# Sums over channels in four column groups with one more product, and recurrent heads' roots in two row groups

**Profile.** How to read it: one execution, slowest core, us unless ns; L and a number is a source line. 1 busy time by engine, 2 the same in 40 slices (tenths; PEclk the granted TensorE clock), 3 DMA queues, 4 the chain that set the end, 5 groups by cost and what they waited for, 6 DMA issues and landing times.

```text
span 2014.4 us, 31629 instructions
## 1 busy us (share of the span) xinstructions
PE 1978.8 (98%) x13534; PEld 1812.5 (90%) x13534; DVE 1506.5 (75%) x1996; ACT 1020.5 (51%) x1404; POOL 0.2 (0%) x4
## 2 busy tenths in 40 slices
PE   7999999999999999999999999999999999999999
PEld 7999899889998888999988899998988899989887
DVE  5577675868878777788888567999756659999564
ACT  4474755464444343444444474545654655455742
POOL 0000000000000000000000000000000000000000
PEclk9999999999999999999999999999999999999999
DMA  7443334957888989888889634543355445444353
GB/s 253 162 154 123 130 139 154 351 178 267 322 329 333 340 340 342 313 314 326 318 348 342 232 131 164 188 163 131 132 183 188 148 170 185 147 147 147 141 195 125
DMA packets 63995, 442.83 MB, mean 220 GB/s; under 512 B 7248, under 2 KB 7536, under 8 KB 12400
## 3 DMA queue, kind: packets, MB, share of 16 engines
q1 hardware_dynamic: 61776, 433.90, 58.5%
q10 hardware_dynamic: 2080, 6.92, 1.0%
HBM read 438.68 MB, written 2.11 MB: 219 GB/s over the span
## 4 chain that ended last, share of the span: by engine, by line
PE 87%; DVE 10%; ACT 2%; issue 1%; DMA 0%; ACTq 0%; DVEq 0%
PE PS L528 16%; PE PS L529 16%; PE PS L530 16%; PE PS L476 11%; PE PS L475 11%; PE PS L474 11%; PE PS L466 6%; DVE UG L1315 3%; DVE WL L961 3%; PE PS L561 1%; ACT WH L1735 1%; DVE RAW L970 0%; DMA X<-in_x 0%; DVE Y L1003 0%; PE PS L808 0%
## 5 line engine op out<-in xcount | busy, mean ns | idle before, releaser
L961 DVE TENSOR_TENSOR WL<-RAW,WH 128x1024 fp32r<-128x1024 f32 (+1 forms) x636 | 763.2, 1208 | 420.9 <-ACT WH L1735 419.4
L1735 ACT ACTIVATE WH<-RAW 128x1024 fp32r<-128x1024 f32 (+1 forms) x636 | 659.4, 1047 | 785.8 <-PE PS L530 441.7
L528 PE MATMUL PS<-HTh,WH 128*128 128x256 f32 x2928 | 841.5, 287 | 4.2 <-DVE HTl L957 2.6
L529 PE MATMUL PS<-HTl,WH 128*128 128x256 f32 x2928 | 829.6, 283 | 0.0
L530 PE MATMUL PS<-HTh,WL 128*128 128x256 f32 x2928 | 829.5, 283 | 0.0
L528 PEld LDWEIGHTS PS<-HTh,WH 128*128 128x128 f32 x2928 | 560.9, 192 | 17.8 <-issue 14.2
L529 PEld LDWEIGHTS PS<-HTl,WH 128*128 128x128 f32 x2928 | 561.2, 192 | 0.6
L530 PEld LDWEIGHTS PS<-HTh,WL 128*128 128x128 f32 x2928 | 560.8, 192 | 0.0
L970 DVE SCALAR_TENSOR_TENSOR RAW<-RAW,CB 128x2048 f32<-128x2048 f32 x96 | 219.3, 2285 | 0.0
L476 PE MATMUL PS<-WH,Ul 128*128 128x512 f32 x512 | 201.7, 394 | 0.0
L475 PE MATMUL PS<-WL,Uh 128*128 128x512 f32 x512 | 200.7, 392 | 0.0
(11 more groups left out here) (282 smaller groups left out, 1707.3 us busy)
## 6 DMA issues: line engine op xcount, KB each, us to landing
RAW<-in_w_in SPq DMA_DIRECT2D x112, 1024.0 KB, 4.8
RAW<-in_ada_w SPq DMA_DIRECT2D x96, 1024.0 KB, 6.1
RAW<-in_w_up SPq DMA_DIRECT2D x64, 1024.0 KB, 5.4
RAW<-in_w_down SPq DMA_DIRECT2D x64, 1024.0 KB, 6.3
RAW<-in_w_out SPq DMA_DIRECT2D x48, 1024.0 KB, 4.8
RAW<-in_w_pw SPq DMA_DIRECT2D x8, 1024.0 KB, 4.8
RAW<-in_w_in SPq DMA_DIRECT2D x8, 768.0 KB, 4.1
RAW<-in_w_q_up SPq DMA_DIRECT2D x6, 1024.0 KB, 4.7
```

What stands on the lines that cost most here:

```text
L528: e.matmul(out, sh, ah, start=first and i % 2 == 0, stop=False, skip_group_check=True)
L529: e.matmul(out, sh, al, start=False, stop=False, skip_group_check=True)
L961: e.tensor_tensor(m[f"WL{j % NHL}"][:, 0:nk * w], m[f"RAW{i % NRAW}"][:, k0 * w:(k0 + nk) * w], m[f"WH{j % NHL}"][:, 0:nk * w].bitcast(F32 ...
L1735: e.activation(m[f"WH{j % NHL}"][:, 0:nk * w], m[f"RAW{i % NRAW}"][:, k0 * w:(k0 + nk) * w], ACT.Copy).then_inc(signals["high"], 1)
```

**Timings so far.**

| what | value |
|---|---|
| median of 3 executions | 2014.14 us (2013.62 to 2017.81) |
| profiled execution, its own time | 2016.5 us |
| span of the profile | 2014.4 us |
| granted TensorE clock, mean | 0.998 of full speed |
| busy: PE, PE weight load, DVE, ACT | 98%, 90%, 75%, 51% of the span |
| chain that ended last | PE 87%, DVE 10%, ACT 2%, issue 1% |
| DMA | mean 220 GB/s |

**Computes.**

```python
# first block
attn = rmsnorm(sliding_window_attention(...), attn_out_gain)        # mean over 1024 channels, once
o = o * lax.rsqrt(jnp.mean(o * o, axis=-1, keepdims=True) + EPS) * norm_gain   # 8 recurrent heads of 128
mixed = concatenate([attn, rnn * gate]) @ w_out
x = x + rmsnorm(mixed); x = x + rmsnorm(relu(rmsnorm(x) @ w_up) ** 2 @ w_down)
# second block, for each of 2 layers
h = rms_norm(x, norm_g) * (1 + scale) + shift
z = h @ w_in                      # latents, gates, convolution input
attn = causal_block_attention(...)                                   # 8 heads
u = causal_depthwise_conv(u_val * sigmoid(u_gate))                   # 31 taps
u = silu(layer_norm(u, conv_ln_g, conv_ln_b))                        # two means over 1024 channels
y = concatenate([attn * silu(gate), (u @ w_pw + b_pw) * silu(conv_gate)]) @ w_out
x = x + gate * y
```

**Change tried.** A helper `spread_sum` writes the eight products of a sum with 128x32 of the ones instead of 128x128, tile i to the partitions 32*(i % 4) to 32*(i % 4) + 31 of the bank, so that four partial sums lie in four column groups of the array. ScalarE copies the 128x256 of partial sums to SBUF, and one more product with the 128x128 ones adds the parts (each is there 32 times, so the later scale is divided by 32). That is done for the attention norm once and for both sums of the channel norm in each of the two layers. It adds a copy on ScalarE and two steps to the attention strand, and two steps to the channel norm: its second sum is issued at step 6 instead of 5, its root is taken at step 9 instead of 7, and its last output is written at step 14 instead of 12. The sums of four recurrent heads go to two column groups (partitions 0, 1 and 32, 33) instead of four rows of one group, and the spreading of the roots takes 32 rows from two row groups, the two banks by turns.

```diff
@@ -64,7 +64,6 @@
             rot[base + 32 + i, base + i] = -1.0
             rot[base + i, base + 32 + i] = 1.0
     out["rot"] = rot
-    out["hot"] = np.repeat(np.arange(15)[None, :] == 7, 128, 0) * 1.0
     out["hot2"] = np.repeat(np.arange(33)[None, :] == 1, 128, 0) * 1.0
     hotr = np.zeros((128, 32))
     hotr[:64, 0] = 1.0
...
@@ -535,6 +534,15 @@
         if n.pair >= 2:
             free[2 * n.pair] = free[2 * n.pair + 1] = n.taken
 
+    def spread_sum(b, of, ready=None):
+
+        for i in range(8):
+            if ready:
+                pe.wait_ge(*ready(i))
+            at = 32 * (i % 4)
+            op = mm(b, 0, 256, ones[:, 0:32], of(i), i < 4, i >= 4, slice(at, at + 32))
+        return op
+
     def keep_warm(n):
 
 
@@ -621,9 +629,13 @@
         b = small()
         pe.wait_ge("cn", 16)
         pe.wait_ge("att_sq", 1)
-        for i in range(8):
-            op = mm(b, 0, 256, ones, S[:, i, 0:256], i == 0, i == 7)
-        op.then_inc(signals["att_ss"], 1)
+        spread_sum(b, lambda i: S[:, i, 0:256]).then_inc(signals["att_ss"], 1)
+        free[b] = ("att_part", 1)
+        yield
+        yield
+        b = small()
+        pe.wait_ge("att_part", 1)
+        mm(b, 0, 256, ones, m["MXB"][:, :], True, True).then_inc(signals["att_ss"], 1)
         free[b] = ("att_root", 1)
         yield
         yield
@@ -686,19 +698,23 @@
                     b = small()
                     pe.wait_ge("cn", 16)
                     pe.wait_ge("r_sq", 4 * hh + 4)
-                    for i in range(4):
-                        op = mm(b, 0, 256, cn("hot")[:, 7 - i:11 - i], SR[:, 4 * hh + i, :], i == 0, i == 3,
-                                slice(0, 4))
+                    for r in range(2):
+                        for i in range(2):
+                            op = mm(b, 0, 256, cn("hot2")[:, 1 - r:33 - r], SR[:, 4 * hh + 2 * i + r, :], r == 0, r == 1,
+                                    slice(32 * i, 32 * i + 32))
                     op.then_inc(signals["r_ss"], 1)
                     free[b] = ("r_root", hh + 1)
-                for i in range(0, 4, 2) if n == 5 else ():
-                    b = small()
+                if n == 5:
+                    pair = [small(), small()]
                     pe.wait_ge("r_ms", hh + 1)
                     for k in range(2):
-                        op = mm(b, 256 * k, 256 * k + 256, ident[0:4, i + k:i + k + 1].broadcast_to([4, 128]),
-                                HS[0:4, :], k == 0, k == 1)
-                    op.then_inc(signals["r_wide"], 1)
-                    free[b] = ("r_unit", 2 * hh + i // 2 + 1)
+                        for i, b in enumerate(pair):
+                            at = 32 * i
+                            op = mm(b, 256 * k, 256 * k + 256, ident[at:at + 32, at + k:at + k + 1].broadcast_to([32, 128]),
+                                    HS[at:at + 32, :], k == 0, k == 1)
+                            if k:
+                                op.then_inc(signals["r_wide"], 1)
+                                free[b] = ("r_unit", 2 * hh + i + 1)
                 yield
         for hh in range(2):
             while ("late", hh) not in flags:
@@ -823,21 +839,27 @@
         UG, UV = m["UG"], m["UV"]
         while any(strand in course.strands for strand in taps):
             yield
-        for n in range(13):
+        for n in range(15):
             if n == 0:
                 b = small()
                 pe.wait_ge("taps0", 124 * L + 124)
                 pe.wait_ge("taps1", 124 * L + 124)
-                for i in range(8):
-                    op = mm(b, 0, 256, ones, UG[:, i, :], i == 0, i == 7)
-                op.then_inc(signals["n_sum"], 1)
+                spread_sum(b, lambda i: UG[:, i, :]).then_inc(signals["n_sum"], 1)
+                free[b] = ("n_part", 2 * L + 1)
+            if n == 2:
+                b = small()
+                pe.wait_ge("n_part", 2 * L + 1)
+                mm(b, 0, 256, ones, m["R2"][:, :], True, True).then_inc(signals["n_sum"], 1)
                 free[b] = ("n_mean", L + 1)
-            if n == 5:
+            if n == 6:
                 b = small()
-                for i in range(8):
-                    pe.wait_ge("n_sq", 4 * L + i // 2 + 1)
-                    op = mm(b, 0, 256, ones, UV[:, i, 0:256], i == 0, i == 7)
-                op.then_inc(signals["n_ss"], 1)
+                spread_sum(b, lambda i: UV[:, i, 0:256], lambda i: ("n_sq", 4 * L + i // 2 + 1)).then_inc(
+                    signals["n_ss"], 1)
+                free[b] = ("n_part", 2 * L + 2)
+            if n == 8:
+                b = small()
+                pe.wait_ge("n_part", 2 * L + 2)
+                mm(b, 0, 256, ones, m["MXB"][:, :], True, True).then_inc(signals["n_ss"], 1)
                 free[b] = ("n_root", L + 1)
             yield
 
@@ -1087,6 +1109,9 @@
         yield
         course.small_bank()
         yield
+        yield
+        course.small_bank()
+        yield
         dve.wait_ge("att_root", 1)
         e.reciprocal(RB[:, :], RB[:, :]).then_inc(signals["att_ms"], 1)
         yield
@@ -1220,7 +1245,7 @@
                     course.small_bank()
                 if n == 4:
                     dve.wait_ge("r_root", hh + 1)
-                    e.reciprocal(HS[0:4, :], HS[0:4, :]).then_inc(signals["r_ms"], 1)
+                    e.reciprocal(HS[0:64, :], HS[0:64, :]).then_inc(signals["r_ms"], 1)
                 if n == 5:
                     wide = [small(), small()]
                 if n == 6:
@@ -1449,23 +1474,23 @@
         UG, MU, RV = m["UG"], m["R2"], MXB
         while any(strand in course.strands for strand in taps):
             yield
-        for n in range(13):
-            if n in (0, 5):
+        for n in range(15):
+            if n in (0, 2, 6, 8):
                 b = small()
-            if n == 2:
-                dve.wait_ge("n_sum", L + 1)
-                e.tensor_scalar(MU[:, :], b[:, 0:256], 1.0 / 1024, None, ALU.mult).then_inc(signals["n_mean"], 1)
+            if n == 3:
+                dve.wait_ge("n_sum", 2 * L + 2)
+                e.tensor_scalar(MU[:, :], b[:, 0:256], 1.0 / (32 * 1024), None, ALU.mult).then_inc(signals["n_mean"], 1)
                 dve.wait_ge("n_mean", L + 1)
-            for f in range(4 * n - 8, 4 * n - 4, 2) if n in (2, 3) else ():
+            for f in range(4 * n - 12, 4 * n - 8, 2) if n in (3, 4) else ():
                 tt("n_sub", UG[:, f:f + 2, :], UG[:, f:f + 2, :], bc_tok(MU[:, :], 2), ALU.subtract)
-            if n == 7:
+            if n == 9:
                 dve.wait_ge("n_root", L + 1)
                 e.reciprocal(RV[:, :], RV[:, :]).then_inc(signals["n_ms"], 1)
                 dve.wait_ge("n_ms", L + 1)
-            for f in range(4 * n - 28, 4 * n - 24, 2) if n in (7, 8) else ():
+            for f in range(4 * n - 36, 4 * n - 32, 2) if n in (9, 10) else ():
                 tt("n_scale", UG[:, f:f + 2, :], UG[:, f:f + 2, :], bc_tok(RV[:, :], 2), ALU.mult)
-            if n >= 9:
-                f = 2 * n - 18
+            if n >= 11:
+                f = 2 * n - 22
                 dve.wait_ge("p_h", 8 * L + f // 2 + 1)
                 tt("p_l", HTl[:, 8 + f:10 + f, :], UG[:, f:f + 2, :], HTh[:, 8 + f:10 + f, :].bitcast(F32),
                    ALU.subtract)
@@ -1828,7 +1853,12 @@
         b = small()
         yield
         act.wait_ge("att_ss", 1)
-        e.activation(MXB[:, :], b[:, 0:256], ACT.Sqrt, scale=1.0 / 1024.0, bias=EPS_COL).then_inc(
+        e.activation(MXB[:, :], b[:, 0:256], ACT.Copy).then_inc(signals["att_part"], 1)
+        yield
+        b = small()
+        yield
+        act.wait_ge("att_ss", 2)
+        e.activation(MXB[:, :], b[:, 0:256], ACT.Sqrt, scale=1.0 / (32 * 1024.0), bias=EPS_COL).then_inc(
             signals["att_root"], 1)
         yield
 
@@ -1911,7 +1941,7 @@
                 if n == 4:
                     act.wait_ge("r_ss", hh + 1)
                     act.wait_ge("r_wide", 2 * hh)
-                    e.activation(HS[0:4, :], b[0:4, 0:256], ACT.Sqrt, scale=1.0 / 128.0, bias=EPS_COL[0:4, :]).then_inc(
+                    e.activation(HS[0:64, :], b[0:64, 0:256], ACT.Sqrt, scale=1.0 / 128.0, bias=EPS_COL[0:64, :]).then_inc(
                         signals["r_root"], 1)
                 if n == 5:
                     course.small_bank()
@@ -2076,21 +2106,26 @@
         UG, UV = m["UG"], m["UV"]
         while any(strand in course.strands for strand in taps):
             yield
-        for n in range(13):
-            if n == 0:
-                course.small_bank()
-            if n == 5:
+        for n in range(15):
+            if n == 1:
+                act.wait_ge("n_sum", 2 * L + 1)
+                act.wait_ge("l_h", 2 * L + 2)
+                e.activation(m["R2"][:, :], b[:, 0:256], ACT.Copy).then_inc(signals["n_part"], 1)
+            if n == 7:
+                act.wait_ge("n_ss", 2 * L + 1)
+                act.wait_ge("n_scale", 4 * L)
+                act.wait_ge("rope_t", 2)
```

(19 more changed lines are left out.)

**Effect.** Change in run time: -0.28%.

The changed kernel takes 2009.45 us (median of 13, 2007.74 to 2012.94), the kernel before in the same comparison 2015.83 us (13, 2011.80 to 2019.83). The ratio is 0.9972, with a 95% interval of 0.9963 to 0.998: 0.28% faster, about 5.6 us (4.0 to 7.5 by the interval; the two medians differ by 6.4), where 14.6 us had been forecast.

A forecast was written before the change was run, and what follows sets the result against it. The prediction took TensorE to bound the kernel where the change acts; shorter sums and root spreading save 12.6 us together, plus 1 us credited in each layer, 14.6 us forecast, giving 1999.5 us, range 1996 to 2005.

The forecast's parts named there:

- TensorE bounds the kernel, and small products add their time to the end: Where the change acts, TensorE is 87% of the chain of waits; small products stand between weight products without idle time.
- Eight products in four column groups take 1.1 us instead of 3.62: Norm sums on TensorE: products to four different column groups run side by side, about 1.1 us instead of 3.62.
- The added product costs 0.43 us and 0.2 us around it; each sum saves 1.85 us, 9.3 in all: Five norm sums: after the added product's 0.43 us and some 0.2 us interruption, each saves about 1.85 us, 9.3 in all.
- Heads' sums and roots save 0.8 and 0.86 us, twice: Recurrent heads: sums fall by about 0.8 us each, spreading the roots from two row groups saves 0.86 us, both twice.
- Two later steps of the channel norm give back 1 us in each layer: Channel norm's root two steps later: its reciprocal no longer stands ahead of OL but ahead of splits; 1 us credited per layer.
- The copies of the parts have a step's time to land, so they are hidden: Copies of partial sums: a step's time to land should hide them, so no cost was counted.
- The strongest case on the other side: TensorE waits 5 us for five copies, the pointwise product's input comes 11.2 us late, the old wait stays: 2018 us.
- the silent step: Unstated assumption that nothing but the named products changes; it had no term in the sum.

**Why the prediction was wrong.**

**The main cause.** The change made the kernel 0.28% faster, about 5.6 us, where 14.6 us were forecast, because two costs took back much of what it gained. The larger is a shift of addresses. The diff removes 15 columns of a constant, 60 bytes in each partition; as each tile starts at a multiple of 32 bytes, every tile behind the constants moves down by 32 bytes, among them Uh and Ul (the high and the low part of the MLP's inner activations), which TensorE loads as weights in the down projection. Its 1,536 products then start every 0.233 us instead of 0.229 us, 6.6 us in all, with the granted clock at 1.00 in both. With the columns kept, unused, the changed kernel took a ratio of 0.9944 to the kernel before instead of 0.9972; with nothing but the shift made in the kernel before, that one became slower, ratio 1.0039 (1.0026 to 1.0053); and with a pad of 32 bytes ahead of Uh and Ul alone the changed kernel took 0.9942. The second cost is a new wait of 3.6 us in the first block: the attention norm's root and reciprocal come later and stand in front of the recurrence's tile FR, for which TensorE then waits. With the attention norm's sum alone undone that wait was gone and the ratio was 0.9952. With the columns kept and the attention norm's sum undone, the kernel took 1999.33 us, ratio 0.9921.

Point by point:

- *TensorE bounds the kernel, and small products add their time to the end.* Right: it is 89% of the chain in the profile after, and each shortened sum brings the next weight product forward by as much.
- *Eight products in four column groups take 1.1 us instead of 3.62.* Right, 1.07 us in the trace. By the Trainium skill (TensorEngine Tiling (Array Packing), Overview), tiles of 32 columns give up to 4 times; the trace agrees, 3.62 to 1.07 us, 3.4 times.
- *The added product costs 0.43 us and 0.2 us around it; each sum saves 1.85 us, 9.3 in all.* Right, slightly high: by the starts of the products behind them each of the five sums netted about 1.8 us (the attention sum 2.3 less and 0.45 more for the added product; the other four net the same to 0.1 us), 9.1 us in all.
- *Heads' sums and roots save 0.8 and 0.86 us, twice.* Right: 0.83 us for each sum and 0.86 us for each pair of roots in the starts of the products behind them, 3.4 us in all.
- *Two later steps of the channel norm give back 1 us in each layer.* The direction was right, the size too small. The wait of 2.4 us for OL, the low part of the attention output that the output projection reads, vanished entirely in both layers, and the products behind it start 2.6 us earlier each time. TensorE has no wait for a split behind it in the changed kernel. The delay alone, put into the kernel before, took 0.29% off (ratio 0.9971, 0.9962 to 0.9981), with both waits gone. The term should have been the two waits whole, 4.9 us (5.2 by the starts of the products), and not 2. That the four weight buffers are what covers the splits now standing behind the reciprocal is likely, but was not tried.
- *The copies of the parts have a step's time to land, so they are hidden.* The copies themselves were: the first ran at 265.86 us, right behind its sum, and TensorE has no wait for a part anywhere. What the step missed is that the root, too, came two steps later, and for the attention norm only the channel norm's shift had been looked at. There the later root fell behind ScalarE's store and a table load (1.07 and 1.28 us; in the kernel before the load ran while the sum was still under way, and the store came after the root), so the reciprocal began at 277.20 instead of 270.30 us, and VectorE's 5.0 us of norm work stood ahead of the recurrence's last levels. TensorE waited 3.6 us for them. With the attention sum as before, that wait was gone and the ratio was 0.9952 instead of 0.9972, and with the constant kept as well 0.9921 instead of 0.9944. The order of work behind this is read from the timelines; no run moved the two steps of this norm alone. The strongest case on the other side had named waits for the copies of parts and a late input of the pointwise product, not this one; neither of the two showed.
- *That nothing but the named products changes.* This was the silent step, and it failed by the largest amount, 6.6 us: the line of the diff that removed a constant had no term in the sum, and its shift of Uh and Ul slowed 1,536 products that the diff doesn't touch.

The sum with measured terms, from the starts of the products in the two profiles: 9.1 us less for the sums, 3.4 for the heads, 5.2 for the waits on OL; 6.6 more for the shifted operands, 3.8 for the new wait, and 1.5 for a stretch of half clock right behind it. The changed kernel's profile has one more such stretch, at 1,756 us (1.6 us), and lacks one that the kernel before has at 304 us (1.5 us less). Together that is 5.7 us less, where the ratio says 5.6. The spans of the two profiles differ by 6.4 us (2014.4 and 2008.0): before any changed line acts, the changed kernel's profile is already 1.2 us ahead, and some smaller differences, such as a wait for Y of 1.6 instead of 0.9 us, partly cancel that. So the agreement is good to about a microsecond and no better.

**What to carry to other kernels.**

Read every line of a diff that changes the size of a tile as a change of all addresses behind it, and compare the spacing of products that the diff doesn't touch; it may pay to pin the operands of the longest stage with a pad before anything else is tuned. When a step is added to a chain that runs beside the main work, look in the profile at what the engine in order does next to the moved instruction: a delay can free an operand that was waiting behind it (4.9 us gained here by two empty steps) or hold one up (3.6 us lost).

**What the runs showed of the hardware.**

- **32 bytes of address change the pace of TensorE.** In the built programs Uh begins at byte 159,296 of each partition in the kernel before, a multiple of 64, and at 159,264 in the changed one, a multiple of 32 only; Ul lies 32,768 bytes behind it. (The tiles ahead of Uh fill 158,144 and 158,112 bytes; 1,152 bytes that the program sets aside come first.) The moving operands WH and WL (the halves of the weights) didn't move. The first pass took 175.55 to 175.56 us in every profiled kernel with the first place and 178.97 us in every one with the second, whatever else differed, four kernels besides the first and two besides the changed one. By the Trainium skill (SBUF — State Buffer, Operand start alignment) a float32 operand must start at a multiple of 4 bytes, so both places are legal; they differ in time alone. It isn't a rule for all operands: the products with AH and AL, 512 columns wide too, start every 0.233 us at either place, those with HTh and HTl, which never moved, every 0.227 us, and those with OH and OL went from 0.232 to 0.234 us. What in the pairing of addresses decides was not tried and stays open.
- **The clock fell at the new wait.** At the end of the wait for FR (a tile of the recurrence) and behind it the kernel after shows (us, PE busy, granted clock, DMA share, GB/s)

```profile
284.00:287.00 3.00, 0.14 (x1) 1.00 0.00 0
287.00:288.00 1.00, 1.00 (x10) 1.00 0.00 0
288.00:289.00 1.00, 1.00 (x8) 0.57 0.44 66
289.00:290.00 1.00, 1.00 (x7) 0.50 0.50 164
290.00:291.00 1.00, 1.00 (x6) 0.50 0.95 401
291.00:292.00 1.00, 1.00 (x9) 0.72 0.95 401
```

  TensorE was idle for 3.6 us, worked again for 1.3 us, and was then granted half its speed (1.2 of 2.4 GHz) for about 3 us, which cost 1.5 us in the starts of the products. With the pad ahead of Uh and Ul it was the same. With the constant kept instead, the clock fell 1 us before the work resumed at 288.20 us and stayed low for nearly 7 us, about 2.6 us lost:

```profile
287.00:288.00 1.00, 0.00 (x0) 0.60 0.00 0
288.00:289.00 1.00, 0.80 (x3) 0.50 0.00 0
...
290.00:294.00 4.00, 4.00 (x21) 0.50 0.74 262
```

  All three profiled kernels that have this wait show such a stretch there, and none of the five others shows it from 284 to 300 us. By the Trainium skill (TensorE: Matmul & The Clock Gate, What's actually happening) the gate has two levels, full and half clock; the rows agree, 0.50 at the bottom and only edges between. Such a stretch also appeared in places without a long wait right ahead of it (304 us in the kernel before), and not after every wait: behind a wait of 1.9 us near 1,755 us the changed kernel's profile has one and that of the kernel before has none. So a single wait of a few microseconds must be priced with a possible 1.5 to 2.6 us on top.
